# Hybrid decoder layer on eight cores: x normalised one tile ahead, one convolution group per slot at first, and stepped reads on TensorE in place of stepped writes

## The diff under test

- The rows of x are squared, scaled and turned earlier: ScalarE squares the first two tiles before the first b_x copy, and the next ones in slots 0 and 1; VectorE and GpSimd scale tile t in slot t - 2; TensorE turns tile u + 1 between and after the a_val and a_glu products of slot u.
- The square roots of the row norms, of x and of y, go from ScalarE (Sqrt) and VectorE (reciprocal) to GpSimd: a multiply-add, and a power of -0.5.
- `CONV_AT`: slots 4 to 23 have one convolution group, slots 24 to 29 two. Before, slots 4 to 7 and 28 and 29 had two and those between had one. The spreads of v, the weight casts and the copies of w_out, w_pg and w_pe follow new lists.
- TensorE reads u for b_x and b_gate (j >= 24) with a step of 128 elements, so the products come out in natural row order. The stepped write of `bxb` and the stepped read in the product for `mixB` become plain. `mixB` is now in natural order, and the w_out product takes its columns as weights with a step of four.
- The order of `gates` and the b_gate product is turned round in slots 28 to 31.

```diff
-CONV_AT = [[] if u < 4 or u >= 30 else [2 * (u - 4), 2 * (u - 4) + 1] if u < 8 else [2 * u - 28, 2 * u - 27] if u >= 28 else [u]
-           for u in range(NU)]
+CONV_AT = [[] if u < 4 or u >= 30 else [u - 4] if u < 24 else [2 * u - 28, 2 * u - 27] for u in range(NU)]
+
+SPREAD_AT = [[] for u in range(NU)]
+for _i in range(NU):
+    _w = max(3, 4 * (_i // 4) - 1)
+    SPREAD_AT[max([_w] + [u for u in range(NU) if _i - 4 in CONV_AT[u]])].append(_i)
+
+CAST_AT = [[] for u in range(NU)]
+for _n in range(RING, 40):
+    _u = slot_done(_n - RING)
+    if 10 <= _n < 37:
+        _u += 1
+        while _u < 31 and (len(CAST_AT[_u]) >= (2 if _u % 4 == 0 or _u >= 28 else 0 if _u % 4 == 3 else 1) or any(CAST_AT[_u + 1:])):
+            _u += 1
+    CAST_AT[_u].append(_n)
+
+
+PRE_AT = [[] for u in range(NU)]
+_k = 0
+for _u in range(4, NU):
+    for _i in range(0 if _u % 4 == 3 else 2 if _u % 4 == 1 and _u < 28 else 1):
+        if _k < 26:
+            PRE_AT[_u].append(_k)
+            _k += 1
+assert _k == 26
...
-                    i = pe.matmul(ps[:], lhsT=w[:, kc * 128:(kc + 1) * 128], rhs=uT[:, kc, nt * TN:(nt + 1) * TN],
-                                  start=(kc == 0), stop=(kc == 7))
+                    if j >= 24:
+
+                        i = pe.matmul(ps[:].rearrange("p (q r) -> p q r", r=4), lhsT=w[:, kc * 128:(kc + 1) * 128],
+                                      rhs=uT[:, kc, nt * TN:(nt + 1) * TN].rearrange("p (r q) -> p q r", r=4),
+                                      start=(kc == 0), stop=(kc == 7))
+                    else:
+                        i = pe.matmul(ps[:], lhsT=w[:, kc * 128:(kc + 1) * 128], rhs=uT[:, kc, nt * TN:(nt + 1) * TN],
+                                      start=(kc == 0), stop=(kc == 7))
...
-                            lhs = mixB[:, kc - 8, nt * TN + r * 128:nt * TN + (r + 1) * 128]
+                            lhs = mixB[:, kc - 8, nt * TN:(nt + 1) * TN].rearrange("p (q r) -> p q r", r=4)[:, :, r]
...
-                for c, nt in A1_AT[u]:
+                for j, (c, nt) in enumerate(A1_AT[u]):
                     inproj(c, nt, ("av", c, nt), e_av)
                     inproj(8 + c, nt, ("ag", c, nt), e_ag)
+                    if u < 3:
+                        turn_x(4 * u + 4 + 2 * j)
+                        turn_x(4 * u + 5 + 2 * j)
+                        if u == 2 and j == 1:
+                            turn_xs()
                 for i_ in CONV_AT[u]:
                     conv_a(i_)
                     if i_ == 1:
@@ -567,19 +602,12 @@
                         pe.wait_ge(v_const, 1)
                     if i_ > 0:
                         stats(i_ - 1)
-                gates(u)
-                if u in (1, 2):
-                    turn_x(4 * u + 4)
-                    turn_x(4 * u + 5)
+                if u < 28:
+                    gates(u)
                 inproj(32 + u // 4, u % 4, ("bg", u), e_bg)
-                if u == 0:
-                    turn_x(4)
-                    turn_x(5)
+                if u >= 28:
+                    gates(u)
                 if u < 3:
-                    turn_x(4 * u + 6)
-                    turn_x(4 * u + 7)
-                    if u == 2:
-                        turn_xs()
                     bx(u + 1)
...
                 if nt == 3:
-                    act.activation(out=stB[:, c, :], in_=rq(ps[:])[:, 1:4, 127:128].rearrange("p a b -> p (a b)"),
-                                   func=AF.Copy).then_inc(a_stB, 1)
+                    act.activation(out=stB[:, c, :], in_=ps[:, TN - 3:TN], func=AF.Copy).then_inc(a_stB, 1)
                 if u >= 4:
                     act.wait_ge(e_cb, u - 2)
                 o = KB - 1 + nt * TN
-                act.activation(out=nat(bxb[:, o:o + TN]), in_=rq(ps[:]), func=AF.Copy).then_inc(a_bx, 1)
+                act.activation(out=bxb[:, o:o + TN], in_=ps[:], func=AF.Copy).then_inc(a_bx, 1)
...
-            for k in range(4):
+            for k in range(8):
                 square_x(k)
-            root_x(0)
             bx_copy(0)
             act.wait_ge(v_dec, 3)
             for u in range(NU):
@@ -755,25 +769,23 @@
                     act.wait_ge(e_stat, NU)
                     act.activation(out=mean_i[:], in_=psS[0][:], func=AF.Copy).then_inc(a_mean, 1)
                     act.activation(out=m2_i[:], in_=psS[0][:], func=AF.Square).then_inc(a_msq, 1)
-                if u in (1, 2):
-                    square_x(4 * u + 4)
-                    square_x(4 * u + 5)
                 for j, (c, nt) in enumerate(A1_AT[u]):
                     tanh_glu(c, nt)
-                    if u in (1, 2) and j == 0:
-                        square_x(4 * u + 6)
-                        square_x(4 * u + 7)
-                        if u == 2:
+                    if u == 1:
+                        square_x(12 + 2 * j)
+                        square_x(13 + 2 * j)
+                        if j == 1:
                             square_xs()
-                        root_x(u + 1)
                 for i_ in CONV_AT[u]:
                     conv_out(i_)
-                gate_exp(u)
+                if u < 28:
+                    gate_exp(u)
                 tanh_bg(u)
+                if u >= 28:
+                    gate_exp(u)
                 if u == 0:
-                    for k in range(4, 8):
+                    for k in range(8, 12):
...
-                dve.scalar_tensor_tensor(out=rq(mixB[:, c, nt * TN:(nt + 1) * TN]), in0=nat(h[:]), scalar=0.5, in1=rq(thg[u % 2][:]),
+                dve.scalar_tensor_tensor(out=mixB[:, c, nt * TN:(nt + 1) * TN], in0=h[:], scalar=0.5, in1=thg[u % 2][:],
...
+            pre_rows(1)
             for u in range(NU):
                 xb_half(u)
                 if u == 30:
@@ -988,26 +995,22 @@
                     dve.reciprocal(out=rstd_i[:], in_=m2_i[:]).then_inc(v_rln, 1)
                 for j, (c, nt) in enumerate(A1_AT[u]):
                     glu(c, nt)
-                    if u in (1, 2) and j == 0:
-                        pre_rows(u + 1)
+                    if u < 3:
+                        uT_scale(4 * u + 4 + 2 * j)
+                        uT_scale(4 * u + 5 + 2 * j)
+                        if u == 2 and j == 1:
+                            uT_scale_s()
                 if u >= 2:
                     lru(u - 2)
                 for i_ in CONV_AT[u]:
                     conv_half(i_)
-                b_first(u)
-                if u in (1, 2):
-                    uT_scale(4 * u + 4)
-                    uT_scale(4 * u + 5)
+                if u < 28:
+                    b_first(u)
                 bg_silu(u)
-                if u == 0:
-                    pre_rows(1)
-                    uT_scale(4)
-                    uT_scale(5)
-                if u < 3:
-                    uT_scale(4 * u + 6)
-                    uT_scale(4 * u + 7)
-                if u == 2:
-                    uT_scale_s()
+                if u >= 28:
+                    b_first(u)
+                if u < 2:
+                    pre_rows(u + 2)
...
+            def root_x(t):
+
+                for k, n, R in ((4 * t, 4, 128), (16, 1, NS))[:1 + (t == NT - 1)]:
+                    pool.wait_ge(a_sqx, k + n)
+                    pool.tensor_scalar(out=ssq[:R, k:k + n], in0=ssq[:R, k:k + n], scalar1=1.0 / D, scalar2=EPS, op0=ALU.mult,
+                                       op1=ALU.add).then_inc(p_rs, 1)
+                    pool.wait_ge(p_rs, 2 * t + 1 + 2 * (k == 16))
+                    pool.wait_ge(p_zero, 3)
+                    pool.tensor_tensor(out=rstd[:R, k:k + n], in0=ssq[:R, k:k + n], in1=mhalf[:R, 0:1].to_broadcast([R, n]),
+                                       op=ALU.pow).then_inc(p_rs, 1)
...
             for u in range(NU):
-                if u in (1, 2):
-                    pre_rows(u + 1)
                 for i_ in CONV_AT[u]:
                     if i_ + 2 < NU:
                         taps(i_ + 2)
                 square_a(u)
+                if u < 2:
+                    pre_rows(u + 2)
                 if u % 4 == 3 and u // 4 + 2 < 8:
                     diag_b(u // 4 + 2)
                     load_wri(u // 4 + 2)
-                for n in range(RING, len(PIECES)):
-                    if slot_done(n - RING) == u:
-                        cast(n)
-                if 5 <= u < 31:
-                    pre_cast(u - 5)
+                for n in CAST_AT[u]:
+                    cast(n)
+                for k in PRE_AT[u]:
+                    pre_cast(k)
```

More of the change, by code:

```diff
@@ L174, in build_nc @@
     sq2 = new("sq2", [128, 18])
+    mhalf = new("mhalf", [128, 1])
     uTs = new("uTs", [128, 8, NS], BF16)
@@ L332, in build_nc @@
                                         "y", "smp", "stA2"))
-        p_zero, p_xn, p_T, p_dB, p_mul, p_smp, p_a2 = (sem("p_" + n) for n in ("zero", "xn", "T", "dB", "mul", "smp", "a2"))
```

(56 more changed lines are left out.)

## The program it belongs to

```python
u = _rmsnorm(h, g_norm)
z = u @ w_in                       # 1024 -> 5120: a_val, a_glu, a_gate, b_x, b_gate
v = a_val * jax.nn.sigmoid(a_glu)
v, new_a = _causal_dwconv(v, buf_a, w_dw_a, b_dw_a)      # 31 taps
v = jax.nn.silu(_layernorm(v, ln_g, ln_b)) * jax.nn.silu(a_gate)
xb, new_b = _causal_dwconv(b_x, buf_b, w_conv_b, b_conv_b)   # 4 taps
yb, h_last = _rglru(xb, h0, w_r, b_r, w_i, b_i, lam)     # gates, then a scan over time
yb = yb * jax.nn.silu(b_gate)
mix = jnp.concatenate([v, yb], axis=-1) @ w_out
h = h + mix
pe = (p @ w_pe) * jax.nn.sigmoid(h @ w_pg)
h = h + pe
y = _rmsnorm(h, g_final)
```

## Baseline

| | |
|---|---|
| time, median of 3 (lowest to highest) | 808.53 us (807.63 to 809.72) |
| the profiled execution: its time, its span | 809.39 us, 807.8 us |
| TensorE matmuls busy | 661.0 us (82%) |
| VectorE busy | 447.2 us (55%) |
| ScalarE busy | 414.8 us (51%) |
| GpSimd busy | 241.8 us (30%) |
| DMA | 83.47 MB, mean 103 GB/s |
| mean granted TensorE clock, core 7 | 0.938 |

### One profiled run, no edit

How to read it: one execution, slowest core, us unless ns; L and a number is a source line. 1 busy time by engine, 2 the same in 40 slices (tenths; PEclk the granted TensorE clock), 3 DMA queues, 4 the chain that set the end, 5 groups by cost and what they waited for, 6 DMA issues and landing times.

```text
span 807.8 us, 11470 instructions; the slowest of 8 cores (795.6 to 807.8 us)
## 1 busy us (share of the span) xinstructions
PE 661.0 (82%) x3340; PEld 299.3 (37%) x3340; DVE 447.2 (55%) x591; ACT 414.8 (51%) x596; POOL 241.8 (30%) x224
## 2 busy tenths in 40 slices
PE   0646749676799998899999856888899999999982
PEld 0322324232344443344444422333344444444431
DVE  0342372555557776677777765756543555454444
ACT  3156443434367656366766536555533535644454
POOL 4433230532343535235453411355535000000000
PEclk9978788788999999999999987899999999999997
DMA  9940002611272693636264646272175222233111
GB/s 173 239 140 0 1 0 67 126 42 44 80 160 52 143 173 95 166 87 160 61 163 91 120 131 179 60 235 60 38 193 160 80 86 71 79 108 105 56 52 57
DMA packets 52284, 83.47 MB, mean 103 GB/s; under 512 B 9760, under 2 KB 31136, under 8 KB 51504
## 3 DMA queue, kind: packets, MB, share of 16 engines
q1 hardware_dynamic: 42176, 62.95, 25.3%
q0 software_dynamic: 10048, 19.78, 15.9%
HBM read 81.10 MB, written 30.24 MB: 138 GB/s over the span
## 4 chain that ended last, share of the span: by engine, by line
PE 50%; DVE 15%; ACT 13%; issue 13%; DMA 7%; POOL 1%; DVEq 1%; ACTq 0%; SPq 0%; POOLq 0%
PE psg L407 18%; PE psg L496 14%; PE psg L519 7%; DVE xb L909 5%; PE psg L471 4%; DMA cscr<-stage 3%; DVE xb L903 2%; PE psg L431 2%; DMA xrow<-x_p 2%; ACT th L647 2%; PE psg L530 2%; ACT L647 2%; ACT bxb L633 1%; DVE mixB L917 1%; ACT asq L682 1%
## 5 line engine op out<-in xcount | busy, mean ns | idle before, releaser
L407 PE MATMUL psg<-uT,ring 128*128 128x512 bf16 x1024 | 256.4, 405 | 16.2 <-DVE uT L853 9.4
L407 PEld LDWEIGHTS psg<-uT,ring 128*128 128x128 bf16 x1024 | 103.4, 103 | 151.5 <-issue 51.1
L1104 POOL TENSOR_TENSOR T<-maskb,w_sb 128x1152 bf16<-128x1152 bf16 x32 | 69.6, 2180 | 110.2 <-PE psg L440 110.1
L1111 POOL TENSOR_TENSOR asq<-aa 128x512 f32<-128x512 f32 x32 | 35.2, 1099 | 134.1 <-ACT aa L671 134.1
L440 PE MATMUL psg<-vI,T 128*128 128x512 bf16 x288 | 68.8, 385 | 6.5 <-DMA vI<-vscr 6.5
L471 PE MATMUL psg<-uT,ring 128*128 128x512 bf16 x256 | 60.1, 386 | 12.2 <-DVE cvN L932 9.0
L519 PE MATMUL psg<-wpg_sb,h1T 128*128 128x512 bf16 (+1 forms) x272 | 61.5, 379 | 3.2 <-ACT h1T L723 3.2
L633 ACT ACTIVATE bxb<-psg 128x512 bf16<-128x512 f32 x32 | 42.2, 1319 | 38.4 <-PE psg L407 38.4
L496 PE MATMUL psg<-wo_sb,mixB 128*128 128x512 bf16 x256 | 60.5, 379 | 0.0
L496 PE MATMUL psg<-wo_sb,cvN 128*128 128x512 bf16 x248 | 58.7, 379 | 0.0
L909 DVE TENSOR_TENSOR_SCAN xb<-aa,hst,xb 128x512 f32<-128x512 f32 x24 | 51.6, 2152 | 5.8 <-DVE xb L903 5.8
(11 more groups left out here) (170 smaller groups left out, 1056.3 us busy)
## 6 DMA issues: line engine op xcount, KB each, us to landing
ring<-w_in POOLq DMA_DIRECT2D x40, 256.0 KB, 9.1
xrow<-x_p SPq DMA_DIRECT2D x16, 512.0 KB, 25.8
cscr<-stage SPq DMA_DIRECT2D x32, 256.0 KB
cvN<-cscr SPq DMA_DIRECT2D x8, 1024.0 KB, 17.6
cvh<-x_p SPq DMA_DIRECT2D x16, 512.0 KB, 4.5
y_p<-cvh SPq DMA_DIRECT2D x16, 512.0 KB, 3.1
vscr<-vch SPq DMA_DIRECT2D x8, 512.0 KB, 2.7
vI<-vscr SPq DMA_DIRECT2D x32, 128.0 KB
```

The source lines that it names most:

```text
L407: i = pe.matmul(ps[:], lhsT=w[:, kc * 128:(kc + 1) * 128], rhs=uT[:, kc, nt * TN:(nt + 1) * TN], start=(kc == 0), stop=(kc == 7))
L1104: pool.tensor_tensor(out=T[i_ % 2][:].rearrange("p a (b c) -> p (a b) c", c=32), in0=maskb[:].unsqueeze(1).to_broadcast([128, 36, 32]), in ...
L1111: pool.tensor_tensor(out=a2[u % 2][:], in0=aa[u % 2][:], in1=aa[u % 2][:], op=ALU.mult).then_inc(p_a2, 1)
```

## On the chip

Run time went up by 39.1%.

The kernel with the change took 1124.24 us (median), against 808.06 us before: a ratio of 1.3912, 95% interval 1.3897 to 1.3927. That is 316 us slower.

The account below looks back on a forecast made before the run. The prediction took a chain of short steps to decide between 40 and 200 us, and TensorE to bound the kernel from 200 us on. 808.5 - 18 - 8 - 6 - 3 = 773.5 us; predicted 774 us, range 750 to 803.

Parts of the forecast that it names:

- the strongest way to slower: 512 b_x and b_gate matmuls: the stepped moving operand might double them, adding 128 us, about 900 us; slower in all 0.17.
- the rival: The kernel gets slower, most strongly by the 128-element step in 512 matmuls, about 900 us; chance of slower in all 0.17.
- The x tile one slot earlier: Between 40 and 200 us: most of TensorE's 38.7 us wait for normalised rows should go, some only moves; 18 us.
- The better clock: At the start: the denser work may also get a better granted clock; no size given.
- The convolution list: Four groups move from slots 4 to 7 to slots 24 to 27, saving only stalls, the statistics wait; 8 us.
- The plain copies: b_x copy from 1319 to about 686 ns, 20 us of ScalarE, mixB unstepped; mostly off TensorE's path, 6 us.
- the square roots on GpSimd: Row norms: table loads and short steps go with the square roots; 3 us.
- The w_out weights with a step of four: w_out product: the stepped weight loads should hide behind their matmuls; nothing in the sum.

## Review

### Why the prediction was wrong

The forecast was 774 us (750 to 803), the sum of four gains from a better schedule, with the stepped read at nothing in the sum and named only as a risk; the kernel took 1124.24 us. **The main cause is the read of u with a step of 128 columns as the moving operand.** Its 512 matmuls take 0.87 us each instead of 0.25 us: 449.6 us of TensorE's time instead of 128.2 us. The kernel before with this step and nothing else took 1154.23 us; the changed kernel with its read made contiguous, and nothing else altered (so that its b half is computed on rows in the wrong order), took 768.73 us; with jumps of the same 128 columns at every fourth column only, it took 768.24 us. Differences of a few us between kernels with contiguous reads are taken below on the median core, the median over the cores with a mean granted clock above 0.94.

Point by point:

- **The step that failed: how likely and how dear the stepped read is.** The prediction put it at nothing in its sum. It named it as the strongest way to slower, which had 17% in all, and priced it at a doubling, 0.25 to 0.50 us, + 128 us, about 900 us in all, by analogy with a ScalarE copy whose stepped write took 1319 instead of 686 ns. The matmuls took four times a plain one at full clock (0.87 against 0.216 us from start to start), and their busy time rose by 321.4 us. The analogy was unsound: a write with a step of 8 bytes on ScalarE says nothing of a TensorE read at 256 bytes. TensorE reading with a step of 8 bytes did about double (632 against 379 ns in duration, 0.45 against 0.22 us apart), but with steps of 16 and of 256 bytes it took four times as long (0.90 and 0.87 us). The kernel before had no row for such a read, and a range that ended at 803 us was a bet that the unknown price was nil.

  The Trainium skill, page Advanced Engine Details and Errata, section SBUF Cachelines, says that consecutive reads within 16 bytes run at full performance, that at least two hits on such a line are needed to absorb the access latency, and that another line per access brings a penalty. This case's traces agree with the 16 bytes and with the penalty, but not with the two hits: with two columns for each move (a step of 4, or runs of 2) a matmul lasted 632 and 615 ns instead of 379, and only with four columns (383 and 387 ns) was the latency hidden. The measurement decides. By that section a read that changes its line at every column is slow, so it gave the rival a better chance than 17%.
- **A second term was missing: the clock.** The stepped matmuls kept TensorE busy 99 of 100 us, and still the granted clock fell: in a slot where sixteen of them start at 303.87 us it was 1.00 up to 306 us and 0.50 from 308 us until after they had ended. Over the whole kernel the mean clock was 0.783 to 0.787 on the cores of the profiled execution; with the jump at every fourth column only, it was 0.953 to 0.955. The stepped matmuls do not mind, since they take 0.87 us at either clock, but the plain matmuls behind them do: the a_val and a_glu matmuls took 21.6 us more in all, and the short convolution 26.1 us more (34.0 to 60.1 us). A share of busy time near 100% was no sign of a high clock here.
- **The x tile one slot earlier, counted at 18 us, was right in mechanism.** TensorE's wait for normalised rows fell from 38.7 to 22.6 us, which is 16.1 us, and that for u from 9.4 to 1.9 us. The slow matmuls are not the reason: with the read made contiguous the two waits were 21.2 and 1.9 us, and with the step put alone into the kernel before 39.0 and 7.1 us. What is left is the first wait, 22.2 us, which stands ahead of any matmul that could hide it. The better clock that the prediction held possible for the start came too, with the read made contiguous: 0.99 instead of 0.84 from 20 to 140 us.
- **The convolution list, counted at 8 us, had the right size and the wrong reason.** Without the step, the median core took 768.3 us with the old list and 760.8 us with the new one, 7.5 us. The prediction expected the wait for the convolution statistics to go from the early slots and not to come back in the late ones. It came back: six times and 30.0 us in all with the old list, six times and 28.3 us with the new one (one core of each). What went was a wait for the transfer of the convolution's input, 7.0 us with the old list and none with the new one; that this is the gain fits in size but was not run apart. The match of 8 and 7.5 us is luck.
- **The plain copies, counted at 6 us, were mis-sized.** Without the step, the median core took 772.5 us with the stepped b_x copy and mixB product and 760.8 us with plain ones, 11.7 us. The copy fell from 1319 to 600 ns, 23 us of ScalarE's time where 20 were forecast. TensorE's wait for it fell only from 10.3 to 6.7 us (core 1 of each). The rest came in small falls of other waits, such as that for VectorE's product of a_val and a_glu (7.4 to 3.4 us) and that for the convolution statistics (31.7 to 28.3 us), as fits two engines that are done sooner. How much is owed to the copy and how much to mixB was not run apart.
- **The sum of the gains was near.** Prediction: 35 us. Measured without the step: 808.06 to 768.73 us, 39 us. Less 7.5 and 11.7 us this leaves some 20 us for x ahead, the square roots on GpSimd (counted at 18 + 3 us) and the smaller changes of order; these were not run apart, so the split between them stays open.
- **The w_out weights with a step of four were free,** as said: the stepped loads last 114 instead of 98 ns on average, and the 256 matmuls they belong to are busy 60.5 us in both kernels.

So the other parts of the change were worth 39 us where 35 were forecast, and it paid 356 us for the stepped read that was to free 12 of them. With the contiguous read and the stepped copies, which gives all rows in the right order, the median core took 772.5 us: that is the form of the change to keep.

### What to carry to other kernels

Before an operand of TensorE gets a new access pattern, count how many neighbouring columns it reads before it moves on: one cost 0.87 us for 512 columns, two 0.45 us, four hardly more than the 0.216 us of a plain read. Where an order has to be changed, leave it to an engine with time to spare (the stepped ScalarE copy cost 0.72 us once, the stepped read 0.65 us in each of 8 matmuls), or arrange the data so that runs of four stay together. If a change hangs on a form that no row of the profile shows, give that form its own chance and its own time, and run it alone first: 64 matmuls of each of eight patterns in one kernel settled it.

### What the runs showed of the hardware

- A matmul of 512 bf16 columns whose moving operand is read with a step of 128 elements takes 0.87 us from start to start, at 2.4 GHz as at 1.2 GHz; the plain one takes 0.216 us at 2.4 GHz and about 0.42 us at 1.2 GHz.
- In a slot of sixteen such matmuls the granted clock fell from 1.00 to 0.50 while TensorE was never idle. With a step of 4 (0.45 us each) sixteen took 7.39 us in a slot and the short convolution behind them ran at the full clock, four in 1.04 us.
- A stepped read that comes back to the same 32 bytes soon (step of 4 in blocks of 16 columns) lasts 436 ns, less than the same step over the whole tile, 632 ns.
- A stepped weight load cost 16 ns more and stayed hidden behind its matmul.
